# Two gate products moved into attention's last steps, fewer kept sums ahead of the router, and y stored in five transfers

### What is the reference?

```python
def pre_mix(x, cond, lw):
    sh1, sc1, g1, sh2, sc2, g2 = adaln(cond, lw['w_ada'], lw['b_ada'])   # silu(cond) @ w_ada + b_ada
    h = rmsnorm(x, lw['norm1_g']) * (1 + sc1) + sh1
    return split_cols(h @ lw['w_in']), (g1, sh2, sc2, g2)     # the last 4 * 1024 columns are the gates

def merge_branches(branches, gates, w_branch, w_out):
    br = jnp.stack(branches, axis=2)
    proj = jnp.einsum('blnc,ncd->blnd', br, w_branch)
    g = jax.nn.sigmoid(gates.reshape(*gates.shape[:2], N_BRANCH, D_MODEL))
    return jnp.sum(g * proj, axis=2) @ w_out

def post_mix(x, branches, gates, mods, lw):
    g1, sh2, sc2, g2 = mods
    x = x + g1 * merge_branches(branches, gates, lw['w_branch'], lw['w_out'])
    h = rmsnorm(x, lw['norm2_g']) * (1 + sc2) + sh2
    return x + g2 * hier_moe(h, ...)        # router, top-1 group, top-2 expert
```

### What does the change do?

Gates (0,0) and (0,1) leave merge. Their latent parts are made as late work in attention's steps 13 and 14 (gate 0) and 18 and 19 (gate 1), their context parts in step 19; the small products of the gated MLP move none of their steps but get new numbers. ScalarE copies the results to two free tiles of `fm`, applies the sigmoid to both before merge, and loads the sigmoid table two steps before attention's end. The weight pair of these gates stands ahead of the first `ada` pair in the ring. Of nine kept sums three instead of five are taken ahead of the router and six instead of four after the experts; their buffers are others. The store of `y` is five transfers, each waiting only for its own tiles.

```diff
-ADA_KEPT = (15, 20, 24)
+ADA_KEPT = (15, 18, 24)
...
+EARLY_GATES = ((0, 0), (0, 1))
...
+    early_gates = take(("in", COL["gates"]), ("in", COL["gates"] + D))
+    late.append(Late("gate", 0, [early_gates[0]], KT))
     late += [Late("mlp", (a, (0, 1, 2, 3)), [], 8) for a in range(2)] + [Late("mlp_last", None, [], 4)]
+    late += [Late("gate", 1, [early_gates[1]], KT), Late("gate_ctx", None, early_gates, 2 * KT)]
...
         for n in range(NB):
-            merge += [Job("gate", (d, n), [u[n]]), Job("proj", (d, n))]
+            if (d, n) in EARLY_GATES:
+                merge.append(Job("proj", (d, n)))
+            else:
+                merge += [Job("gate", (d, n), [u[n]]), Job("proj", (d, n))]
...
-              9: ((9, 1, 2),), 10: ((10, 0, 2),), 11: ((10, 1, 2),), 12: ((11, 0, 1),), 15: ((12, 0, 1),),
-              16: ((13, 0, 1),), 17: ((14, 0, 1),)}
+              9: ((9, 1, 2),), 10: ((10, 0, 2),), 11: ((10, 1, 2),), 12: ((11, 0, 1),), 13: ((12, 0, 2),),
+              14: ((12, 1, 2),), 15: ((13, 0, 1),), 16: ((14, 0, 1),), 17: ((15, 0, 1),), 18: ((16, 0, 2),),
+              19: ((16, 1, 2), (17, 0, 1))}
...
-                    for slot_ in (HOG, HOG + 1, NAK, NAK + 1, SK)] + [view(odd, 4 * P * n, 2, 2 * P) for n in range(4)]
+                    for slot_ in (NAK, NAK + 1, SK)] + [view(odd, 4 * P * n, 2, 2 * P) for n in range(4)] + ada_sums
...
-            sp.dma_start(A["y"], h[:, :, :]).then_inc(y_out, 16)
-            sp.wait_ge(y_out, 16)
+            sp.dma_start(A["y"][:, KT - 1:KT, :], h[:, KT - 1:KT, :]).then_inc(y_out, 16)
+            sp.wait_ge(y_out, 5 * 16)
...
+            for first_, kt in ((0, 2), (2, 4), (4, 6), (6, 7)):
+                sp.wait_ge(h_ready.sem, h_ready.at(DEPTH, kt))
+                sp.dma_start(A["y"][:, first_:kt, :], h[:, first_:kt, :]).then_inc(y_out, 16)
...
+                        elif f.kind == "gate":
+                            mm = pe.matmul(ps[:, 7, :], unit(f.units[0])[:, m, :], h[:, m, 0:LAT], start=(m == 0),
+                                           stop=(m == KT - 1))
+                        elif f.kind == "gate_ctx":
+                            a, k = m // KT, m % KT
+                            mm = pe.matmul(ps[:, 7, a * P:(a + 1) * P], unit(f.units[a])[:, k, :], h[:, k, LAT:T],
+                                           start=(k == 0), stop=(k == KT - 1))
...
+                    if step == NAT - 2:
+                        act.preload_act_table_set("sigmoid_and_others")
...
-                act.preload_act_table_set("sigmoid_and_others")
+                act.wait_ge(late_out.sem, late_out.at(l, len(LATE)))
+                for n in range(2):
+                    act.activation(sg[:, n, :], fm[:, HOG + n, :], ACT.Sigmoid).then_inc(early_gate.sem, 1)
...
-                    dve.wait_ge(*out_of(l, n - 1))
+                    if j.arg in EARLY_GATES:
+                        dve.wait_ge(early_gate.sem, early_gate.at(l, nb_ + 1))
+                    else:
+                        dve.wait_ge(*out_of(l, n - 1))
```

More of the change, by code:

```diff
@@ L143, in make_plan @@
     late += rows("mv", take(("tm", COL["mv"], 0), ("tm", COL["mv"], 1)), 256, ((0, 1), (2, 3), (4,)))
+    early_gates = take(("in", COL["gates"]), ("in", COL["gates"] + D))
+    late.append(Late("gate", 0, [early_gates[0]], KT))
     late += [Late("mlp", (a, (0, 1, 2, 3)), [], 8) for a in range(2)] + [Late("mlp_last", None, [], 4)]
+    late += [Late("gate", 1, [early_gates[1]], KT), Late("gate_ctx", None, early_gates, 2 * KT)]
     merge = []
     for d in range(KT):
-        u = []
+        u = list(early_gates) if d == 0 else []
         for k in range(3):
             ada(3 * d + k)
-            if k < 2:
+            if k < 2 and (d, k) != (0, 0):
                 u += take(*[("in", COL["gates"] + n * D + d * P) for n in (2 * k, 2 * k + 1)])
         for n in range(NB):
-            merge += [Job("gate", (d, n), [u[n]]), Job("proj", (d, n))]
+            if (d, n) in EARLY_GATES:
+                merge.append(Job("proj", (d, n)))
+            else:
+                merge += [Job("gate", (d, n), [u[n]]), Job("proj", (d, n))]
     parts["merge"] = merge
@@ L221 @@
 SUMMED = {pair: q for q, pair in ADA_PAIR.items()}
+GATE_PAIR = [f for f in LATE if f.kind == "gate"][0].units[0] // 2
 def summed_at(q):
@@ L552, in build @@
         m_ready = counted("m_ready", KT)
+        early_gate = counted("early_gate", len(EARLY_GATES))
         logits_full = counted("logits_full", 1)
@@ L626, in layer @@
                     load(l, pair)
-                    at = pair - ADA_PAIR[0]
+                    at = pair - GATE_PAIR
                     if at == -1 or at >= 0 and at % 5 == 3 and at // 5 + 1 < KT:
@@ L1303, in take_late @@
                     f = LATE[n]
-                    if f.kind not in ("tm", "fm", "last"):
+                    if f.kind not in ("tm", "fm", "last", "gate", "gate_ctx"):
                         continue
@@ L1313, in take_late @@
                         act.activation(fm[:, SK, 0:LAT], ps[:, 7, :], ACT.Copy).then_inc(late_out.sem, 1)
+                    elif f.kind == "gate":
+                        act.activation(fm[:, HOG + f.arg, 0:LAT], ps[:, 7, :], ACT.Copy).then_inc(late_out.sem, 1)
+                    elif f.kind == "gate_ctx":
+                        act.activation(fm[:, HOG:HOG + 2, LAT:T], ps[:, 7, 0:2 * P].rearrange("p (a t) -> p a t", a=2),
+                                       ACT.Copy).then_inc(late_out.sem, 1)
                     elif f.kind == "last":
```

### What does the profiler show before the change?

How to read it: one execution, slowest core, us unless ns; L and a number is a source line. 1 busy time by engine, 2 the same in 40 slices (tenths; PEclk the granted TensorE clock), 3 DMA queues, 4 the chain that set the end, 5 groups by cost and what they waited for, 6 DMA issues and landing times.

```text
span 2545.5 us, 35710 instructions
## 1 busy us (share of the span) xinstructions
PE 2412.0 (95%) x13818; PEld 1697.1 (67%) x13818; DVE 1083.1 (43%) x2223; ACT 407.8 (16%) x700; POOL 297.5 (12%) x436
## 2 busy tenths in 40 slices
PE   6999988999999999999889998899999999999994
PEld 5866766555555588788666766755555557888883
DVE  6657544565663221111155765445656613111112
ACT  2232243000000210000023214410000003000002
POOL 0045232000000010000002432300000011000001
PEclk8999999999999899999989999999999998999997
DMA  8310100333332178888721001123343314898882
GB/s 324 116 34 34 61 24 26 124 124 116 127 138 100 50 240 313 306 317 308 275 99 60 35 11 57 34 75 116 124 146 122 121 66 135 311 315 306 309 305 101
DMA packets 59177, 382.26 MB, mean 150 GB/s; under 512 B 7152, under 2 KB 9632, under 8 KB 18336
## 3 DMA queue, kind: packets, MB, share of 16 engines
q1 hardware_dynamic: 47376, 338.19, 37.9%
q0 software_dynamic: 7872, 30.48, 3.3%
q10 hardware_dynamic: 3792, 11.78, 1.2%
HBM read 363.10 MB, written 21.53 MB: 151 GB/s over the span
## 4 chain that ended last, share of the span: by engine, by line
PE 92%; DVE 3%; issue 2%; ACT 1%; DMA 1%; POOL 0%; ACTq 0%; DVEq 0%; POOLq 0%
PE ps L704 36%; PE ps L861 18%; PE ps L868 9%; PE ps L722 5%; PE ps L750 3%; PE ps L810 3%; PE ps L992 3%; PE ps L1063 2%; PE ps L803 1%; PE ps L727 1%; PE ps L1077 1%; PE ps L929 1%; PE ps L894 1%; PE ps L1109 1%; PE ps L1046 1%
## 5 line engine op out<-in xcount | busy, mean ns | idle before, releaser
L704 PE MATMUL ps<-h_sb,ring_sb 128*128 128x512 f32 (+1 forms) x2304 | 638.3, 436 | 0.0
L704 PEld LDWEIGHTS ps<-h_sb,ring_sb 128*128 128x128 f32 x2304 | 354.3, 192 | 276.4 <-issue 276.3
L861 PEld LDWEIGHTS ps<-scr_sb,ring_sb 128*128 128x128 f32 x4096 | 467.3, 192 | 33.3 <-issue 33.3
L861 PE MATMUL ps<-scr_sb,ring_sb 128*128 128x128 f32 x4096 | 467.9, 275 | 3.3 <-ACT scr_sb L1227 3.3
L868 PE MATMUL ps<-ring_sb,scr_sb 128*128 128x512 f32 x512 | 231.9, 596 | 1.2 <-DVE scr_sb L1484 1.2
L1572 DVE SCALAR_TENSOR_TENSOR o_sb<-ring_sb,cond_sb,o_sb 128x256 f32<-128x256 f32 x420 | 185.0, 482 | 7.5
L1496 DVE SCALAR_TENSOR_TENSOR fm_sb<-ps,cs_sb,fm_sb 128x1024 f32 (+1 forms) x48 | 61.6, 1284 | 288.6 <-PE ps L868 288.6
L868 PEld LDWEIGHTS ps<-ring_sb,scr_sb 128*128 128x128 f32 x512 | 92.5, 191 | 95.4 <-issue 93.9
L1221 ACT ACTIVATE scr_sb<-ps 128x640 f32<-128x640 f32 x64 | 45.0, 703 | 671.8 <-PE ps L704 671.8
L704 PE MATMUL ps<-tmr_sb,ring_sb 128*128 128x512 f32 (+1 forms) x512 | 140.7, 438 | 3.7 <-DVE tmr_sb L1475 3.7
L2012 POOL TENSOR_TENSOR scr_sb<-scr_sb 128x640 f32<-128x640 f32 x21 | 32.3, 1540 | 911.2 <-ACT scr_sb L1181 911.0
(11 more groups left out here) (275 smaller groups left out, 2678.0 us busy)
## 6 DMA issues: line engine op xcount, KB each, us to landing
ring_sb<-ws SPq DMA_DIRECT2D x312, 1024.0 KB, 4.9
slot_y<-fm_sb POOLq DMA_DIRECT2D x16, 512.0 KB, 4.2
tmr_sb<-slot_rows POOLq DMA_DIRECT2D x14, 512.0 KB, 4.4
lpa_sb<-lpa ACTq DMA_DIRECT2D x2, 2562.0 KB, 9.5
slot_rows<-zeros POOLq DMA_DIRECT2D x8, 512.0 KB, 8.7
tmr_sb<-wb SPq DMA_DIRECT2D x8, 512.0 KB, 5.6
scr_sb<-wb SPq DMA_DIRECT2D x8, 512.0 KB, 5.7
x_sb<-xT ACTq DMA_DIRECT2D x1, 2560.0 KB, 19.3
```

What stands on the lines that cost most here:

```text
L704: mm = pe.matmul(dst[:, lo:hi_], w(k), src(k, lo, hi_), start=(k == 0), stop=(k == n_k - 1))
L861: mm = pe.matmul(dst[:, ft * P:(ft + 1) * P], w[:, k, :], hb[:, k, :], start=(k == 0), stop=(k == KT - 1))
```

### How fast was the old version?

| | before |
|---|---|
| time, median of 3 runs | 2549.03 us (2547.95 to 2549.79) |
| the profiled execution | 2547.1 us |
| its span | 2545.5 us |
| TensorE matmul (PE) busy | 2412.0 us, 95% |
| VectorE (DVE) busy | 1083.1 us, 43% |
| ScalarE (ACT) busy | 407.8 us, 16% |
| GpSimd (POOL) busy | 297.5 us, 12% |
| mean granted clock of TensorE | 0.973 |
| chain that ended last | PE 92%, DVE 3%, issue 2%, ACT 1%, DMA 1% |

### Did it help?

Change in run time: -1.0%.

The changed kernel takes 2522.19 us (median of 4 runs, 2519.94 to 2523.45) against 2548.49 us for the kernel before (median of 4 runs, 2543.73 to 2549.79): 0.9896 of it, 95% interval 0.988 to 0.9911, so 26.3 us less. The prediction was 2527 us with a range of 2519 to 2536.

What follows compares the result with a forecast made beforehand. The prediction took TensorE to bound the kernel, with the change acting in the few places where it idles. Gates 17, kept sums 1 and store 4 sum to 22 us saved, so 2527 us, range 2519 to 2536.

Steps and rivals of the forecast that it cites:

- The hole swallows the work: Attention steps 13 and 14 should swallow nearly all of their half latent products, about 3.5 us each, in the 4.3 us hole.
- The exposed part: At attention's end step 18 hides about 1 us of 3.5, step 19 0.5 of 7; merge's first projection waits some 0.6 us.
- The clock: In attention's last steps TensorE, kept busy, should hold its clock, which adds 1.5 us a layer to the saving.
- the two gates in two layers: Moving two gate products from merge into attention saves 7 us a layer, with the clock 8.5, so 17 in two layers.
- The kept sums: Ahead of the router eight small products (2.7 us) leave, but the norm feeds the router: 0.5 us a layer saved.
- The store: At the kernel's end, with only an eighth of y left for the last transfer, 4 us come off the 8 us tail.

### Why was the prediction right, and the sizes that were off?

**The main cause.** The time fell because two gate products left merge, where TensorE has no gap, and half of their latent work moved into attention's steps 13 and 14, where TensorE had been waiting for softmax. With the gates alone put back into merge the kernel took 2541.6 us against 2522.2: 19.4 of the 26.3 us. With the same products taken out of merge but all placed in attention's last two steps it took 2538.6 us: 16.4 of those 19.4 us hang on filling the hole. In the traces that is 8.3 and 8.4 us in the two layers: 7.0 of work that is done for nothing, and most of the rest from the clock that this keeps up (step 15 takes 4.8 us instead of 6.1 to 6.3).

**The hole swallows the work.** It was forecast that steps 13 and 14 would take nearly all of a latent product for nothing. They took all of it: step 13 lasts 6.93 us with 3.6 us of added work and 6.92 without, step 14 5.0 us, where it took 4.95 and 5.2 in the two layers before. VectorE's chain sets their length; the wait ahead of step 14's transposes fell from 3.21 to 0.74 us.

**The exposed part.** It was forecast that step 18 would hide about 1 us of 3.5 and step 19 0.5 of 7, plus a 0.6 us wait at merge's start. Step 18 grew from 3.10 to 5.58 us, so 1.1 was hidden, and the wait at merge's start is 0.58 us. A second wait was missed: 0.69 us in step 19, where the context parts need the PSUM bank that ScalarE is still copying from. With it step 19 hid nothing: from its transposes to merge's start it takes 9.32 us instead of 1.25. Up to merge's first product the two steps together grew by 10.5 us in layer 0, which is what was forecast to come back in all; as the forecast's items for them add up to only 9.6, that agreement is in part luck.

**The clock.** 1.5 us a layer were added for a clock that no longer falls. That was right in kind, and half of what the clock can cost here: work whose result is thrown away, put into steps 13 and 14 of the kernel with both gates in merge, made it 6.8 us faster (2534.8 against 2541.6 us), which in the traces is 3.2 and 3.1 us in the two layers. About 1.3 of these lie in step 15 (6.1 to 4.8 us), as foreseen. Most of the rest is a second fall, at merge's start (0.51 in 433.6 to 437.0 us of the kernel with only the gates put back), by which the first gate product takes 10.3 to 10.6 us instead of 8.9. It stood in three of the four layers of the kernel before and of the one with only the gates back, and in neither layer with the discarded work; layer 0 of the kernel before, on whose rows the sum was built, is the one that lacks it. The Trainium skill, in "TensorE: Matmul & The Clock Gate", section "What's actually happening", says that the array's clock is passed at half rate by default and that activity releases it; by that rule added work can shorten the time. The trace agrees: 0.50 without the work, 1.00 with it.

In sum 17 us were forecast for the two gates in two layers; the traces of before and after give 8.1 + 9.9 = 18.0, the kernel with only the gates put back lost 19.4.

**The kept sums: the step that failed.** Five sums ahead of the router became three. The forecast gave this 0.5 us a layer, on the ground that the norm paces the router, so that the 2.7 us of eight products would be hidden. Layer 0 gained 3.1 us, and layer 1 nothing in this pair of traces (-0.1). With five sums put back alone, the trace has 22.4 us in each layer from the norm to the transposes after the router, against a mean of 19.1 in ten layers with three: 3.2 us more. TensorE itself is the pacer there. With three sums too the norm sets only the start: once begun, the router's products run unbroken, 11.18 us busy of 11.20 at a clock of 0.78. With five, the small products run at a granted clock of 0.58 and the router's after them at 0.81. The router's start late and without a wait, 7.3 us behind the first small product, while with three sums they start 3.9 us behind it and even wait 0.59 us for the norm's first tile. The error was to price the slack at the full clock. With five sums the clock stood at half for 10 us in three of four layers (layer 0 before, and both with the sums put back); in the fourth, layer 1 before, it was some 3 us, and five sums cost 0.5 us more there than three sums with as short a fall (19.09 against 18.61 us). The time alone does not prove the price: that kernel took 2526.1 us, 3.9 more than the changed one, but its four runs lie between 2518.3 and 2528.9, and the trace is of the slowest. Why the low stretch is longer in some layers stays open. At the other end the six sums are free, as forecast: they lie under the wait for the gathered rows, 13.5 us of idling before and 10.9 after in layer 0.

**The store.** 4 us were forecast. From the issue of the last transfer to the end of the span it takes 3.3 us against 8.0, so 4.7; the trace with the single transfer put back shows 7.9 us again, though that kernel's median time (2523.9 us) is too close to the changed kernel's to prove it alone. The median from issue to landing is 7.5 us for 2560 KB and 2.9 us for 320 KB, so 2240 KB cost 4.6 us. By an estimate from these two, about 2.2 us are left that do not depend on size; the transfers of 640 KB, with 3.0 us, lie 0.5 under that line. The Trainium skill, in "DMA: Bandwidth & Descriptors", section "Anatomy of one DMA — SWDGE (gpsimd) path", states a constant part of about 2.0 us beside one that grows with the bytes, for transfers issued by GpSimd; these were issued by SyncE, and their numbers come close to it.

**What stays open.** The total was 4.8 us under the forecast's 2527: the kept sums (1 us forecast, 3.0 in the traces), the gates with their clock (17 and 18.0) and the store (4 and 4.7) were each counted too low. Some 2 us were lost ahead of step 14 in layer 1 and some 2.4 won between the router and the store there, most of them around the final norm's first four products, which took 1.35 us against 2.50. They took 2.50 again in the kernel with the gates put back and in the one with the single store. Nothing was changed ahead of step 14 but the product in step 13, which left that step's length alone, and the stretch from layer 1's first product to step 14 takes 345.8 to 348.6 us among seven kernels; the granted clock of the changed kernel is 0.94 in 1560 to 1620 and 1.00 in three others. These are differences between executions and not charged to the change.

### What carries over to other kernels?

When an engine that bounds the kernel has one stage where it waits, move independent work out of a stage where it doesn't, into exactly that wait, and read step by step which steps keep their length: here two steps took 7 us for nothing, one charged 2.5 of 3.5 us and one the full price. Price slack on TensorE at the clock granted there: here eight small products, 1.9 us at full clock, cost 3 us where the clock was at half. A final store can go out in pieces as they are finished: here only the landing of the last eighth was paid for, 3.3 us instead of 8.

### What had not been expected of the hardware

- More work made the kernel faster: 14 us of discarded matmuls gave a time 6.8 us shorter, with the granted clock at 1.00 instead of 0.50 in 411 to 417.
- The clock fell in the midst of back-to-back products of one column. In 7.30 us in which the profile shows TensorE busy throughout, it was granted 0.58, between its two levels of 1.2 and 2.4 GHz, so it changed within the stretch: it was 1.00 for the first 1.2 us, then 0.50 until 4 us into the router's products. The last eight small products ran at 0.22 us a record, against 0.12 for those of a layer that kept 0.97. The waits of up to 0.8 us ahead of them may have a part in it: in the kernel with the gates back all the small products ran at 1.00 and the fall came in the router's. Which of the two it is was not tried.
- The clock can fall again although the engine is already back at work: it was granted 1.00 through attention's last steps, with TensorE busy 4.73 of 7.60 us, and 0.51 in 433.6 to 437.0, the first of merge's unbroken products. The same short waits stand in the kernel with discarded work, without that fall; why it then stays out was not tried.
